# Fourteen low parts of expert weights made by GpSimd instead of VectorE in a two-block transformer kernel

## The diff under test

GpSimd makes the low part of 14 of the 256 items: e = 5, 8, 11, 14, 17 in U0, 68, 73, 78, 83, 88 in V0 and 138, 143, 148, 153 in V1. VectorE leaves these out, TensorE waits for them on a semaphore of their own, and the pieces of `choose` in U0 are taken earlier by 1.8 units for each. On GpSimd's queue the nine of V0 and V1 stand between the row fetches, each ahead of a stated fetch.

```diff
--- before.py
+++ after.py
@@ -158,6 +158,7 @@
     landed = [sem(f"landed{s}") for s in range(RAW)]
     hi_done = sem("hi_done")
     lo_done = sem("lo_done")
+    lo_pool = sem("lo_pool")
     item_used = sem("item_used")
     evac_act = sem("evac_act")
     evac_dve = sem("evac_dve")
@@ -389,6 +390,11 @@
     LASTU = PARTS - 2
     END_BANKS = (4, 5, 6, 7, 0, 1, 2, 3)
     c_first = [QTR * q for q in range(PARTS)]
+    BY_POOL = [5, 8, 11, 14, 17, 68, 73, 78, 83, 88, 138, 143, 148, 153]
+
+    def by_pool(e):
+
+        return sum(b < e for b in BY_POOL)
 
 
     turn_counts = [(0, 0)]
@@ -1349,7 +1355,10 @@
         def activations(i, s, q):
 
             e = u_first[q] - n_static + 4 * i + s
-            pe.wait_ge(lo_done, 4 * i + (u_first[q] + s + 1))
+            if e in BY_POOL:
+                pe.wait_ge(lo_pool, by_pool(e) + 1)
+            else:
+                pe.wait_ge(lo_done, n_static + e + 1 - by_pool(e))
             pe.wait_ge(sums_done, 4 * i + (q * QTR + s + 1))
             both_parts = ps[:, s % 2, 0:2 * SD].rearrange("p (n t) -> p n t", n=2)
             for k0 in range(0, KC, 2):
@@ -1378,7 +1387,10 @@
         def outputs(i, s, q, first, last):
 
             e = v_first[q] - n_static + 4 * i + s
-            pe.wait_ge(lo_done, 4 * i + (v_first[q] + s + 1))
+            if e in BY_POOL:
+                pe.wait_ge(lo_pool, by_pool(e) + 1)
+            else:
+                pe.wait_ge(lo_done, n_static + e + 1 - by_pool(e))
             pe.wait_ge(c_lo_done, 4 * i + (c_first[q] + s + 1))
             fresh = range(8) if q == 0 else range(2) if q <= LASTU else ()
             ends = range(2) if q < LASTU else range(8) if q > LASTU else ()
@@ -2287,15 +2299,33 @@
         pool.memset(x[SG:P, 1], 0.0).then_inc(y_set, 1)
         pool.wait_ge(y_set, 3)
         pool.dma_start(x_kept, x[:, 1]).then_inc(x_away, 16)
+
+        def low_part(e):
+            pool.wait_ge(hi_done, n_static + e + 1)
+            pool.tensor_tensor(lo_e[:, e % 5], raw_e[:, e % 5], hi_e[:, e % 3].bitcast(F32), ALU.subtract
+                               ).then_inc(lo_pool, 1)
+
+        for e in BY_POOL:
+            if e < QTR:
+                low_part(e)
         pool.wait_ge(picked, 2)
         pool.dma_start(gsm[0:SG, 0], gsm[SG:P, 2]).then_inc(pick_in, 16)
         pool.wait_ge(pick_in, 16)
+
+        def rows_before(e):
+
+            part = {2 * QTR: 0, 4 * QTR: 42}[e // QTR * QTR]
+            return part + 22 * (e % QTR - 2) // (QTR - 2) + 3
+
         for n in range(N_ROWS):
             if n == 1:
                 for b in range(2):
                     pool.wait_ge(gates_out[b], 16 + 16 * STEPS // 2)
             if n == 2:
                 pool.wait_ge(x_away, 16)
+            for e in BY_POOL:
+                if e >= QTR and rows_before(e) == n:
+                    low_part(e)
             if n >= 3:
                 pool.wait_ge(row_used, n - 2)
             k = n % N_U
@@ -3193,7 +3223,8 @@
         LOOPS = QTR // RAW
 
         def u_split(i, s, q):
-            split(i + (u_first[q] // 4 + (s + 2) // 4), (s + 2) % 4, 2048)
+            if u_first[q] - n_static + 4 * i + s + 2 not in BY_POOL:
+                split(i + (u_first[q] // 4 + (s + 2) // 4), (s + 2) % 4, 2048)
 
         def add_halves(i, s, q):
 
@@ -3205,7 +3236,7 @@
         settle()
         spent = 0.0
         for n in range(QTR - 2):
-            while spent < SPARE * (n + 1):
+            while spent < SPARE * (n + 1) + 1.8 * by_pool(n + 3):
                 spent += next(choosing, SPARE)
             add_halves(n // 4, n % 4, 0)
             u_split(n // 4, n % 4, 0)
@@ -3349,7 +3380,8 @@
                     low_c(i + (s + 2) // 4, (s + 2) % 4, q)
                 elif q == LASTU:
                     low_c(0, s - 2, q + 1)
-                if not (last and (s >= 2 and q == PARTS - 1 or s == 3 and q != LASTU)):
+                mine = v_first[q] - n_static + 4 * i + s + 2 not in BY_POOL
+                if mine and not (last and (s >= 2 and q == PARTS - 1 or s == 3 and q != LASTU)):
                     split(i + (v_first[q] // 4 + (s + 2) // 4), (s + 2) % 4, 2048)
 
             for m in range(QTR):
```

## The program it belongs to

```python
def peer_ffn(h, w_pq, sub_keys_1, sub_keys_2, w_u, w_v):
    hf = h.reshape(T, D)
    q = (hf @ w_pq).reshape(T, PEER_HEADS, 2, PEER_HALF)
    s1 = jnp.einsum('thd,kd->thk', q[:, :, 0], sub_keys_1)
    s2 = jnp.einsum('thd,kd->thk', q[:, :, 1], sub_keys_2)
    ...                      # top 16 of each, top 16 of their sums: experts, gates
    def expert_block(args):
        hb, ib, gb = args
        u = jnp.take(w_u, ib, axis=0)
        a = jnp.einsum('td,tkd->tk', hb, u)
        c = gb * jax.nn.gelu(a)
        vv = jnp.take(w_v, ib, axis=0)
        return jnp.einsum('tk,tkd->td', c, vv)
```

## Baseline

| | us |
|---|---|
| median of three runs | 2779.04 (2777.41 to 2779.51) |
| the profiled execution's own time | 2779.41 |
| its span | 2777.6 |
| TensorE (PE) matmul busy | 2709.1 (98%) |
| TensorE weight load (PEld) busy | 2377.4 (86%) |
| VectorE (DVE) busy | 2115.5 (76%) |
| ScalarE (ACT) busy | 1319.5 (48%) |
| GpSimd (POOL) busy | 223.1 (8%) |

### Its profile

How to read it: one execution, slowest core, us unless ns; L and a number is a source line. 1 busy time by engine, 2 the same in 40 slices (tenths; PEclk the granted TensorE clock), 3 DMA queues, 4 the chain that set the end, 5 groups by cost and what they waited for, 6 DMA issues and landing times.

```text
span 2777.6 us, 36457 instructions
## 1 busy us (share of the span) xinstructions
PE 2709.1 (98%) x14962; PEld 2377.4 (86%) x14962; DVE 2115.5 (76%) x2745; ACT 1319.5 (48%) x1494; POOL 223.1 (8%) x141
## 2 busy tenths in 40 slices
PE   8999999999999999999999999999999999999998
PEld 6888888789887888887889999997799879998886
DVE  5656777754778654566567999978989898999898
ACT  5544465544444443344553444454444444444444
POOL 0000000000000000000000000001211111124342
PEclk9999999999999999999999999999999999999999
DMA  8555554254545355546545666679999999999996
GB/s 330 194 199 182 186 188 165 87 186 166 182 159 181 135 182 175 191 142 224 186 141 173 235 219 232 237 261 387 394 382 382 387 410 367 381 363 403 395 405 277
DMA packets 114694, 699.37 MB, mean 252 GB/s; under 512 B 13081, under 2 KB 26129, under 8 KB 35873
## 3 DMA queue, kind: packets, MB, share of 16 engines
q1 hardware_dynamic: 74160, 526.22, 51.7%
q0 software_dynamic: 18832, 136.88, 12.4%
q10 hardware_dynamic: 21536, 33.94, 3.3%
HBM read 682.74 MB, written 13.63 MB: 251 GB/s over the span
## 4 chain that ended last, share of the span: by engine, by line
PE 66%; DVE 12%; ACT 4%; DMA 2%; issue 1%; ACTq 1%; DVEq 0%
PE ps L1357 7%; PE ps L846 6%; PE ps L848 6%; PE ps L847 6%; DVE lo_e L2327 6%; PE ps L1360 4%; PE ps L1397 4%; PE ps L1403 3%; PE ps L1398 3%; PE ps L1399 3%; PE ps L1402 3%; PE ps L906 3%; PE ps L908 3%; PE ps L907 3%; ACT hi_e L1496 2%; DMA raw_e<-in_w_v 2%
## 5 line engine op out<-in xcount | busy, mean ns | idle before, releaser
L2330 DVE TENSOR_TENSOR w_lo<-raw,w_hi 128x2048 fp32r<-128x2048 f32 (+3 forms) x243 | 539.4, 2228 | 295.7 <-ACT w_hi L1499 289.3
L1496 ACT ACTIVATE hi_e<-raw_e 128x2048 fp32r<-128x2048 f32 x256 | 489.5, 1913 | 323.1 <-DMA raw_e<-in_w_v 182.7
L2327 DVE TENSOR_TENSOR lo_e<-raw_e,hi_e 128x2048 fp32r<-128x2048 f32 x256 | 586.6, 2291 | 61.1 <-ACT hi_e L1496 58.4
L1499 ACT ACTIVATE w_hi<-raw 128x2048 fp32r<-128x2048 f32 (+3 forms) x243 | 450.8, 1866 | 311.2 <-DMA raw<-in_w_in_2.0 78.8
L1357 PE MATMUL ps<-hT,hi_e 128*128 128x384 f32 x2048 | 553.0, 351 | 8.8 <-DVE lo_e L2327 6.4
L846 PE MATMUL ps<-w_hi,hT 128*128 128x512 f32 (+3 forms) x1280 | 495.1, 387 | 18.8 <-DVE w_lo L2971 10.7
L848 PE MATMUL ps<-w_hi,hT 128*128 128x512 f32 (+3 forms) x1280 | 488.2, 381 | 0.0
L847 PE MATMUL ps<-w_lo,hT 128*128 128x512 f32 (+3 forms) x1280 | 487.8, 381 | 0.0
L1360 PE MATMUL ps<-hT,lo_e 128*128 128x192 f32 x2048 | 370.7, 262 | 0.0
L1360 PEld LDWEIGHTS ps<-hT,lo_e 128*128 128x128 f32 x2048 | 370.5, 188 | 0.0
L1357 PEld LDWEIGHTS ps<-hT,hi_e 128*128 128x128 f32 x2048 | 310.5, 192 | 13.0 <-DVE lo_e L2327 9.6
(11 more groups left out here) (372 smaller groups left out, 4270.8 us busy)
## 6 DMA issues: line engine op xcount, KB each, us to landing
raw_e<-in_w_u_t SPq DMA_DIRECT2D x128, 1024.0 KB, 7.0
raw_e<-in_w_v SPq DMA_DIRECT2D x128, 1024.0 KB, 9.4
raw<-in_w_in_2.0 SPq DMA_DIRECT2D x32, 1024.0 KB, 4.8
raw<-in_odd_w.0 SPq DMA_DIRECT2D x20, 1024.0 KB, 4.7
raw<-in_even_w.3608 SPq DMA_DIRECT2D x16, 1024.0 KB, 4.9
raw<-in_w_out.0 SPq DMA_DIRECT2D x16, 1024.0 KB, 5.0
raw<-in_w_out.1 SPq DMA_DIRECT2D x16, 1024.0 KB, 4.9
raw<-in_w_out_2.0 SPq DMA_DIRECT2D x16, 1024.0 KB, 4.8
```

The lines of the kernel that those rows point to most:

```text
L1496: act.activation(hi_e[:, e % 3], raw_e[:, e % 5], ACT.Copy).then_inc(hi_done, 1)
L1499: act.activation(w_hi[:, s, 0:size], raw[:, s, 0:size], ACT.Copy).then_inc(hi_done, 1)
L2327: dve.tensor_tensor(lo_e[:, e % 5], raw_e[:, e % 5], hi_e[:, e % 3].bitcast(F32), ALU.subtract).then_inc(lo_done, 1)
L2330: dve.tensor_tensor(w_lo[:, s, 0:size], raw[:, s, 0:size], w_hi[:, s, 0:size].bitcast(F32), ALU.subtract).then_inc(lo_done, 1)
```

## Timing with the edit

The edit hardly moved the run time (+0.49%).

The change made the kernel slower: 2791.14 us against 2776.88 us (medians of six runs each), a ratio of 1.0049 with a 95% interval of 1.0040 to 1.0059, or about 13.6 us. The profiled execution took 2793.95 us, with a span of 2792.1 us.

The account below looks back on a forecast made before the run. It took VectorE to bound U0, with DMA also saturated in V0; 7 us gained in U0 and nothing in V0 and V1 gave 2779.0 - 7 = 2772 us, range 2764 to 2780 in 8 of 10 cases.

Parts of the forecast that it names:

- V0 and V1 together at nothing: V0 and V1: some late parts relieve VectorE, others cost 2.8 us, DMA takes back the rest; nothing counted for both.
- 7 us gained in U0: U0: five low parts, 11.0 us, leave VectorE; TensorE's faster items give 5.7 us, with earlier choosing counted as 7 us.
- The 40 us that I had scaled up to all of U0: U0 window: VectorE busy 39.07 of 40 us, 265 matmuls, 4.83 us an item against U2's 4.64, over some 30 items.
- the chain of waits: U0: claimed to run through VectorE's low parts from 1539.69 to 1677.27 us, so VectorE bounds the kernel there.
- TensorE should not wait: U0: high part of 1.93 us plus GpSimd's low part make 7 us, inside the some 9 us the split runs ahead.
- a low part takes GpSimd about 5.0 us, 2.8 more than VectorE: GpSimd's subtraction of 2048 columns: about 5.0 us, estimated from two pieces of 512 in 2.52 us; VectorE takes 2.20 us.
- late low parts as the way to the other side: V0 and V1: all nine end behind late loads, holding back row fetches; about 2793 us; slower by over 0.2% had 0.16.
- 25 us of lateness: V0 and V1, in the slower case: nine late low parts at 2.8 us each, 25 us lost.
- the 11 us of gain: The most that could be gained, set against 25 us lost in the slower case; VectorE's five U0 parts total 11.0 us.
- two or three of the nine should relieve VectorE by 2.2 us each: V0 and V1: two or three of the nine moved parts relieve VectorE by 2.2 us each; others cost 2.8 us.
- the saturated DMA takes back the rest: V0, DMA share 1.00: DMA cancels what relief remains, so V0 and V1 together count nothing.

## Looking back

### Why the prediction was wrong

I forecast 2772 us, 7 us faster; the change took 2791 us, 14 us longer than the kernel before it.

**The main cause.** GpSimd's low parts of the V parts come later than VectorE's did, and TensorE stands waiting for them: 12.2 us in four waits, the longest 4.9 us, two of them followed by stretches at half the clock. I had counted V0 and V1 together at nothing; in one execution they took 12.1 us longer, and with the nine low parts of V0 and V1 alone moved the kernel took 0.37% (0.22 to 0.51%), about 10 us, longer. With the same relief of VectorE and nearly the same interruptions of it (29.4 us in V0 and V1 against 33.5), but nothing from GpSimd for TensorE to wait for, the kernel took only 0.11% (0.02 to 0.21%) more than before; the change took 0.49% (0.40 to 0.59%). Making the low part in four pieces raised those waits to 18.5 us and the loss to 0.84%.

**The step "7 us gained in U0".** This is the failed step that made me forecast a gain: five low parts taken from VectorE were to let TensorE run faster. With the five alone moved the kernel took 0.09% (0.00 to 0.19%) longer, and with all fourteen left out and made by nobody it took just as long as before (ratio 1.0000, 0.9990 to 1.0009). I took a full VectorE for the limit and its removed time for a gain. But TensorE had not 7 us to give: in the kernel before, over the whole of U0, it was idle for 3.8 of 154 us (columns as in the earlier trace rows):

```profile
1532.06:1686.17 154.11, 150.32 (x1030) 148.26 (x1031) 147.26 (x364) 74.44 (x68) 2.97 (x3) 1.00 0.64 226
```

The 40 us that I had scaled up to all of U0 hold 1.6 us of these. And the chain of waits, which I had read as VectorE's from 1539.69 to 1677.27 us, runs through TensorE alone from 1634.15 to 1652.7 us. What there was to gain didn't come early either. The change tells VectorE to choose earlier by 1.8 units for each part it leaves out, so its queue stays as full while the five items run; from item 2 to item 18 U0 took 78.9 us with the fourteen left out and 78.4 us before. Only after that did it run faster, by 3.4 us up to item 32, with TensorE the limit from 1654 us on. That the pacing is what filled the queue is argued from this, not tested by itself.

**The step "TensorE should not wait" for GpSimd in U0.** Right: there a low part was ready 4.7 us after its high part (VectorE's, behind the choosing, 3.8 to 6.2 us before), and TensorE's matmuls waited for GpSimd less than 0.5 us. The 2.2 us lost in U0 and U1 hang on one VectorE operation of 0.29 us that stood for 4.70 us behind GpSimd's fifth subtraction; TensorE then waited 2.6 us for VectorE.

**The step that a low part takes GpSimd about 5.0 us, 2.8 more than VectorE.** The duration was right, 4.62 us. What I made of it was not: the delay is the duration and what stands ahead of it. For five items, the time from the end of the high part to the end of the low part; TensorE's four waits were for the last four:

| item | before | the change |
|---|---|---|
| 68 | 2.59 us | 7.07 us |
| 73 | 2.32 | 4.87 |
| 83 | 7.81 | 13.03 |
| 138 | 2.32 | 4.60 |
| 143 | 3.67 | 6.69 |

Item 83 stood 7.3 us in GpSimd's queue behind a row fetch that waited for VectorE. I had named late low parts as the way to the other side, at 2793 us, and gave 16% to anything slower by over 0.2%. That this number comes near is in part luck. Its 25 us of lateness is what the nine items show in sum (24.4 us more than before), but they came behind row fetches, VectorE's operations and GpSimd's own duration rather than late loads, TensorE waited for four of them alone, and the 11 us of gain set against it weren't there.

**The step "two or three of the nine should relieve VectorE by 2.2 us each" in V0 and V1.** In sum they did not. I had left out that the two engines stop each other: all nine subtractions in V0 and V1 held up a VectorE operation, by 1.4 to 4.5 us each and 33.5 us in all, against 20.6 us (9 of 2.29) taken from it. The SBUF page of the Trainium skill ("SBUF — State Buffer", section "Who interferes with whom") says that a VectorE instruction with two SBUF inputs contends with a GpSimd instruction that reads SBUF, and that the one issued second is blocked until the first ends. The traces agree: 0.28 us became 4.58 us, GpSimd's 4.62 us became 5.72 us behind VectorE, and VectorE's reductions that read PSUM kept their 0.56 us under GpSimd's subtractions in U0. With VectorE still making all 256 low parts and GpSimd making subtractions that nobody needs, this alone cost 0.66% (0.49 to 0.83%); with VectorE relieved of the fourteen it cost the 0.11% above, so in the change the relief pays for most of it.

**The step "the saturated DMA takes back the rest".** It agrees with the relief by itself: with the low parts left out V0 took 162.5 us, 162.7 us before, and ScalarE's high parts waited 59.7 us for loads there, 53.3 us before. That DMA is the limit there wasn't tested.

### What to carry to other kernels

Before work moves to an idle engine, ask two things of the trace: is the freed time of the busy engine worth anything (leave the work out and time that), and when will the result be ready at the one who waits for it, with the new engine's queue and duration. A slower engine is only free where its consumer has that much slack. For two-operand work in SBUF VectorE and GpSimd aren't two engines: here nine subtractions, 45.6 us on GpSimd, held VectorE up for 33.5 us.

### What the runs showed of the hardware

- GpSimd and VectorE change turns at instruction ends: four pieces of 512 columns took 8.28 us with VectorE's operations between them and 5.03 us where nothing stood in the way. The sum of VectorE's stops hardly changed (29.5 against 33.5 us), only their length.
- A VectorE operation on one SBUF operand can stand too: the TENSOR_SCALAR of 128 x 256 floats in U0, 0.29 us before, took 4.70 us under GpSimd's subtraction. Others ran on: under four of the five subtractions in U0 VectorE's MAX8, FIND_INDEX8 and MATCH_REPLACE8 of 128 x 64 or 128 x 128 floats kept their 0.20 to 0.29 us, and so these four held nothing up by more than 0.2 us.
- GpSimd's subtraction of 128 x 2048 floats took 4.62 us with two different operands, and 3.60 us with one operand twice or with a single broadcast column as the second. "GPSIMD Engine Reference" of the Trainium skill, section 3.1 ("Elementwise — side-by-side cycle accounting"), gives 4497 ns against VectorE's 2293 ns for a `tensor_tensor` addition with N = 2048 in fp32; the first case agrees (4.62 and 2.29 us), for the other two no run here shows the reason.
- One idle time of TensorE of 4.90 us was followed by products 0.43 us apart instead of 0.23, up to 5.5 us after it began again. Another of 3.30 us, at 2235 us, was not followed by a fall: the granted clock stayed at 1.00 in the 10 us after it.
